# One transformer kernel's chunked recurrence: new positions for the last factors, the bonus, the convolution taps, and the ends of y and of the output product

**Trace summary.** How to read it: one execution, slowest core, us unless ns; L and a number is a source line. 1 busy time by engine, 2 the same in 40 slices (tenths; PEclk the granted TensorE clock), 3 DMA queues, 4 the chain that set the end, 5 groups by cost and what they waited for, 6 DMA issues and landing times.

```text
span 1703.3 us, 26805 instructions
## 1 busy us (share of the span) xinstructions
PE 1661.0 (98%) x10118; PEld 1357.3 (80%) x10118; DVE 945.9 (56%) x1389; ACT 433.5 (25%) x721; POOL 984.1 (58%) x596
## 2 busy tenths in 40 slices
PE   8999999999999999999999999998989999999998
PEld 6888888888766778888888877877868788888887
DVE  5665551226656356655662159977756666655103
ACT  4000000016867221111100131223353332333001
POOL 3666666767572376666677744601205576666674
PEclk9999999999999999999999989999999899999999
DMA  5444443323241134444443322210002222222332
GB/s 214 142 146 148 147 147 113 110 99 113 87 120 33 50 105 148 148 142 142 147 156 104 101 85 74 92 58 3 3 2 87 74 90 96 99 99 99 100 110 88
DMA packets 52112, 175.43 MB, mean 103 GB/s; under 512 B 6272, under 2 KB 8704, under 8 KB 51904
## 3 DMA queue, kind: packets, MB, share of 16 engines
q1 hardware_dynamic: 43056, 144.64, 25.4%
q10 hardware_dynamic: 8976, 29.63, 5.3%
HBM read 169.46 MB, written 2.10 MB: 101 GB/s over the span
## 4 chain that ended last, share of the span: by engine, by line
PE 93%; DVE 3%; ACT 2%; issue 1%; POOL 1%; DMA 0%; ACTq 0%; SPq 0%; DVEq 0%; POOLq 0%
PE banks L728 25%; PE banks L730 25%; PE banks L729 25%; PE banks L1197 4%; PE banks L1053 1%; PE banks L1026 1%; PE banks L760 1%; PE banks L1037 1%; PE banks L761 1%; PE banks L766 1%; PE banks L848 1%; PE banks L1023 1%; PE banks L1172 1%; PE banks L801 1%; PE banks L803 0%
## 5 line engine op out<-in xcount | busy, mean ns | idle before, releaser
L600 POOL TENSOR_TENSOR w_lo<-w_raw,w_hi 128x1024 fp32r<-128x1024 f32 x256 | 636.3, 2486 | 21.3
L598 POOL TENSOR_SCALAR w_hi<-w_raw 128x1024 fp32r<-128x1024 f32 x256 | 288.9, 1128 | 555.0 <-DMA w_raw<-in_slabs 475.4
L728 PE MATMUL banks<-h_hi,w_hi 128*128 128x512 f32 x1376 | 540.5, 393 | 0.7 <-POOL w_lo L600 0.6
L730 PE MATMUL banks<-h_hi,w_lo 128*128 128x512 f32 x1376 | 535.6, 389 | 0.0
L729 PE MATMUL banks<-h_lo,w_hi 128*128 128x512 f32 x1376 | 535.5, 389 | 0.0
L728 PEld LDWEIGHTS banks<-h_hi,w_hi 128*128 128x128 f32 x1376 | 258.3, 188 | 60.5 <-issue 6.0
L729 PEld LDWEIGHTS banks<-h_lo,w_hi 128*128 128x128 f32 x1376 | 258.3, 188 | 54.7 <-issue 1.7
L730 PEld LDWEIGHTS banks<-h_hi,w_lo 128*128 128x128 f32 x1376 | 258.3, 188 | 54.0
L728 PE MATMUL banks<-act_hi,w_hi 128*128 128x512 f32 (+1 forms) x550 | 209.6, 381 | 0.0
L729 PE MATMUL banks<-act_lo,w_hi 128*128 128x512 f32 (+1 forms) x550 | 209.3, 381 | 0.0
L730 PE MATMUL banks<-act_hi,w_lo 128*128 128x512 f32 (+1 forms) x550 | 209.3, 381 | 0.0
(11 more groups left out here) (389 smaller groups left out, 1841.2 us busy)
## 6 DMA issues: line engine op xcount, KB each, us to landing
w_raw<-in_slabs SPq DMA_DIRECT2D x260, 512.0 KB, 3.5
adaw<-in_ada ACTq DMA_DIRECT2D x48, 512.0 KB, 3.5
relb<-in_relb ACTq DMA_DIRECT2D x8, 256.0 KB, 3.0
out_y<-xT SPq DMA_DIRECT2D x16, 128.0 KB, 1.8
w_raw<-in_slabs SPq DMA_DIRECT2D x4, 256.0 KB, 5.3
xT<-in_x SPq DMA_DIRECT2D x1, 1024.0 KB, 9.3
block<-in_block ACTq DMA_DIRECT2D x1, 704.0 KB, 6.5
xT<-in_x SPq DMA_DIRECT2D x2, 256.0 KB, 3.8
```

The costliest lines, as they stand in the source:

```text
L598: nc.gpsimd.tensor_scalar(w_hi[:, r, :], w_raw[:, r, :], 1.0, 1.0, ALU.mult, ALU.mult).then_inc(S("w_hi"), 1)
L600: nc.gpsimd.tensor_tensor(w_lo[:, r, :], w_raw[:, r, :], w_hi[:, r, :], ALU.subtract).then_inc(S("w_split"), 1)
L728: mm(out, hi, rhs_hi, start=start, stop=False, skip_group_check=True)
L730: return mm(out, lo, rhs_hi, start=False, stop=stop, skip_group_check=True)
```

**Timings so far.**

| what | before |
|---|---|
| median of 3 runs | 1702.42 us |
| the profiled execution's own time, and its span | 1705.13 us, 1703.3 us |
| busy share of PE, DVE, ACT, POOL | 98%, 56%, 25%, 58% |
| first half of the recurrence, about 1129 to 1198 us: PE busy | 60.40 of 69 us |
| second half, 1198 to 1268 us: PE busy, granted clock | 63.60 of 70 us, 0.96 |
| granted TensorE clock, 1190 to 1195 and 1263 to 1267 us | 0.57, 0.50 |
| one pass of an `out2` product in the chain of work that ended last | 0.23 us |

**Reference program.**

```python
def wkv7_scan(r, decay, k, v, kk, a):          # 8 heads of 64
    def step(S, inp):
        r_t, w_t, k_t, v_t, kk_t, a_t = inp
        s_kk = jnp.einsum('bhij,bhj->bhi', S, kk_t)
        S = (S * w_t[:, :, None, :] - s_kk[..., None] * (a_t * kk_t)[:, :, None, :]
             + v_t[..., None] * k_t[:, :, None, :])
        return S, jnp.einsum('bhij,bhj->bhi', S, r_t)
    ...
def token_mix(h, ...):
    p = h @ w_in
    ...
    u = causal_dwconv(u * sigmoid(u_gate), conv_dw_w, conv_dw_b)      # 31 taps, 512 channels
    u = silu(layer_norm(u) * conv_ln_g + conv_ln_b)
    ...
    y = wkv7_scan(rh, decay, kh, vh, kk, a)
    y = layer_norm(y) * lnx_g + lnx_b                                 # per head
    bonus = sum(rh * kh * r_k, axis=-1) * vh
    y = (y + bonus) * g
    return concatenate([u, y], axis=-1) @ w_out
```

**Modification.** In the first half, the first transpose no longer stands behind the last projection's wait (two banks change places for it), both key squares are made before the recurrence, `bonus` of the first half follows the `tb` moves, `decays(1, 1)` stands ahead of the w and z moves, and `factors(1, 1)` and `bonus(1, 1)` stand ahead of the g moves and so of the states. The first half keeps 6 taps instead of 10, and the second has 18 instead of 14, differently placed. In both halves `end_y` is cut up by chunk, and a chunk's part is issued behind the state product of that chunk. In the second half `begin_y(1)` stands before `conv_stat`, two output tiles of the first half are split ahead of the states, and the `out2` product of the first four slabs takes its k blocks in the order 4, 5, 0 to 3, and, for all four slabs last, 6 and 7. Four parts of the plan take other banks.

```diff
             "rt2", "y2", "r5", "w+z", "g+rho", "hd", "y", "d"]
+MIX_ORDER = (4, 5, 0, 1, 2, 3, 6, 7)
...
             unit += len(parts)
+for name, banks in (("g", (2, 0)), ("rho", (2, 0)), ("y", (2, 3)), ("d", (4, 2))):
+    for g in range(2):
+        number, _, *rest = plan[1, name, g]
+        plan[1, name, g] = (number, banks[g], *rest)
+(a, b, *rest), (c, d, *_) = plan[0, "tk", 0], plan[0, "tb", 0]
+plan[0, "tk", 0], plan[0, "tb", 0] = (a, d, *rest), (c, b, *rest)
 return plan
...
 mW, mS, mZ, w_ = k_, v_, rk_a[half], rk_w[half]
 for g in range(2):
     ready("factors", g, half)
+    turned_over(k_, "tk", g, half)
     if half == 0 and g == 0:
         pe.wait_ge(S("in2_shifted"), 15)
-    turned_over(k_, "tk", g, half)
     turned_over(mZ, "tb", g, half)
...
 in_turn(1, w_pairs, "rho", half)
 in_turn(1, hd_pairs, "hd", half)
 begin_y(0, half)
+begin_y(1, half)
 if half:
     conv_stat()
-begin_y(1, half)
...
+    if c == 1:
+        pe.wait_ge(S("rk_turn_rho"), 12 * half + 12)
+        for g in range(2):
+            ready("rho", g, half)
+    for g in range(2):
+        end_y(c, g, half, r_, mHD if c == 1 else mS)
 for g in range(2):
     pe.wait_ge(S(f"rk_state{g}"), (NC - 2) * (half + 1))
-    ready("rho", g, half)
-    end_y(g, half, r_, mS)
+    end_y(NC - 1, g, half, r_, mS).then_inc(S(f"rk_mm{g}"), 1)
...
-def end_y(g, half, r_, mS):
-    pe.wait_ge(S("rk_turn_rho"), 12 * half + 12)
+def end_y(c, g, half, r_, state):
     b = RK_PLAN[half, "y", g][1]
-    for c in range(1, NC):
-        for e in range(2):
-            s = mHD if c == 1 else mS
-            last = mm(bank[b][CH * e:CH * e + CH, CH * c:CH * c + CH], block_of(s, by_feature, e, g, 0 if c == 1 else c),
-                      block_of(r_, by_feature, e, g, c), start=False, stop=True, skip_group_check=True)
-    last.then_inc(S(f"rk_mm{g}"), 1)
+    for e in range(2):
+        last = mm(bank[b][CH * e:CH * e + CH, CH * c:CH * c + CH], block_of(state, by_feature, e, g, 0 if c == 1 else c),
+                  block_of(r_, by_feature, e, g, c), start=False, stop=True, skip_group_check=True)
+    return last
...
 def conv_stat():
-    pe.wait_ge(S("rk_rho"), 4)
+    pe.wait_ge(S("rk_hd"), 4)
     pe.wait_ge(S("conv_sums"), 5)
     mm(conv_rs[:, :], const("mean512"), conv_power, start=True, stop=True).then_inc(S("conv_stat"), 1)
...
 values_turned(1)
 recurrence(1)
 centred(1)
+at = SLAB_AT["out2"]
+def mixed(m, ks, begins=False, ends=False):
+    return product(bank[m], at + m, (at + m) % RING, h_hi, h_lo, ks=ks, start=begins, stop=ends, at_slab=ks[0],
+                   wait_k=lambda k: pe.wait_ge(S("mix_split"), MIX_ORDER.index(k) + 1))
+for m in range(2):
+    mixed(m, (4, 5), begins=True)
 centred_sums(1)
-at = SLAB_AT["out2"]
+for m in range(2):
+    mixed(m, range(4))
 pe.wait_ge(S("rk_d"), 4)
+for m in (2, 3):
+    mixed(m, (4, 5), begins=True)
+    mixed(m, range(4))
 for m in range(NT):
-    product(bank[m], at + m, (at + m) % RING, h_hi, h_lo, ks=range(4), stop=False,
-            wait_k=(lambda k: pe.wait_ge(S("mix_split"), k + 1)) if m == 0 else None)
-for m in range(NT):
-    product(bank[m], at + m, (at + m) % RING, h_hi, h_lo, ks=range(4, 8), start=False, at_slab=4,
-            wait_k=(lambda k: pe.wait_ge(S("mix_split"), k + 1)) if m == 0 else None)\
-        .then_inc(S("slab_done"), 1)
+    mixed(m, (6, 7), ends=True).then_inc(S("slab_done"), 1)
 for m in range(4, KD - 1):
     pe.wait_ge(S("mid_a"), m - 3)
     product(bank[m % 4], at + m, (at + m) % RING, h_hi, h_lo).then_inc(S("slab_done"), 1)
...
     move("p1", mP, g, half)
 for g in range(2):
     move("x", mX, g, half)
-if half == 0:
-    key_square_of(1, 1)
 for g in range(2):
     move("q2", mQ, g, half)
 if half == 0:
...
         act.wait_ge(S("rk_" + ("r3" if lvl == 1 else "r4")), 2 * half + g + 1)
         move(f"rt{lvl}", mP, g, half)
         move(f"y{lvl}", mQ, g, half)
+if half == 0:
+    decays(1, 1)
 for g in range(2):
     move("w", mW, g, half)
     move("z", mZ, g, half)
-if half == 0:
-    decays(1, 1)
-else:
+if half:
     for j in range(4):
         act.wait_ge(S("conv_normed"), j + 1)
         f(conv_square[j], conv_out[:, j, :], ACT.Square).then_inc(S("conv_square"), 1)
...
     for g in range(2):
         if half == 0:
             act.wait_ge(S("rk_factors"), 2 + g + 1)
-        else:
-            for j in (2 * g, 2 * g + 1):
-                act.wait_ge(S("conv_normed"), 4 + j + 1)
-                f(conv_out[:, j, :], conv_out[:, j, :], ACT.Silu, bias=vec("conv_ln_b", j)).then_inc(S("conv_silu"), 1)
         move("y", y_of[half], g, half)
+    if half:
+        conv_silus(0, 2)
+def conv_silus(a, b):
+    for j in range(a, b):
+        act.wait_ge(S("conv_normed"), 4 + j + 1)
+        f(conv_out[:, j, :], conv_out[:, j, :], ACT.Silu, bias=vec("conv_ln_b", j)).then_inc(S("conv_silu"), 1)
 def values_turned(half):
     for g in range(2):
...
         decays(0, 1)
     if m == 13:
         key_square_of(1, 0)
+        key_square_of(1, 1)
 values_turned(0)
 recurrence(0)
 values_turned(1)
 recurrence(1)
 centred(1)
+conv_silus(2, 4)
 centred_rs(1)
...
     move("tk", half, g, lambda b: v.tensor_copy(rows(tokK, g), b))
     move("tb", half, g, lambda b: v.tensor_scalar(rows(tokB, g), b, -1.0, None, ALU.mult))
+if half == 0:
+    bonus(0, 0)
+    bonus(0, 1)
+else:
+    convolve(2)
 for g in range(2):
     move("ar", half, g, lambda b: masked(mAR, b, "niu", g))
     move("p0", half, g, lambda b: masked(mP, b, "np0", g))
...
 if half:
     first_r()
 if half == 0:
-    bonus(0, 0)
-    bonus(0, 1)
     prepare(1, 0)
 else:
     convolve(6)
...
     move("p2", half, g, lambda b: v.tensor_copy(rows(mP, g), b))
 if half == 0:
     key_floor(1)
-if half:
-    convolve(4)
 for g in range(2):
     dve.wait_ge(S("rk_r1"), n0 + g + 1)
     add_r("r2", g)
-convolve(3 if half else 4)
+    if half and g == 0:
+        convolve(1)
+convolve(1 if half else 2)
 for g in range(2):
     dve.wait_ge(S("rk_r2"), n0 + g + 1)
     add_r("r3", g)
 if half:
-    convolve_to(len(taps))
+    convolve(4)
 else:
+    convolve(2)
     key_scale(1, 0)
     key_scale(1, 1)
     factors(1, 0)
...
         prepare(1, 1)
     elif half == 0:
         bonus(1, 0)
-        convolve(6)
+        factors(1, 1)
+        convolve(2)
     elif lvl == 1:
+        convolve_to(len(taps))
         out(0)
     else:
         dve.wait_ge(S("second_mm"), 2)
         for j in range(4):
             v.tensor_tensor(conv_out[:, j, :], conv_out[:, j, :], bank[6][:, :], ALU.subtract)\
                 .then_inc(S("conv_normed"), 1)
+if half == 0:
+    bonus(1, 1)
 for g in range(2):
     move("g", half, g, lambda b: v.tensor_tensor(rows(mG, g), b, every_chunk(const("eye64")), ALU.add))
...
 for g in range(2):
     de = d_end[half][:, 8 * g:8 * g + 8].unsqueeze(2).to_broadcast([P, NC, CH])
     move("hd", half, g, lambda b: v.tensor_tensor(rows(mHD, g), b, de, ALU.mult))
-if half == 0:
-    bonus(1, 1)
+if half:
+    dve.wait_ge(S("rk_out"), 2)
+    for j in (4, 5):
+        mix_split(j)
 for c in range(1, NC - 1):
     for g in range(2):
         dve.wait_ge(S(f"rk_step{g}"), (NC - 2) * half + c)
...
-factors(1, 1)
 recurrence(1)
 for g in range(2):
     dve.wait_ge(S(f"rk_mm{g}"), RK_PLAN[1, "y", g][0])
...
     mix_split(j)
 out(1)
 dve.wait_ge(S("rk_out"), 4)
-for j in range(4, 8):
+for j in (6, 7):
     mix_split(j)
 dve.wait_ge(S("x_final"), 8)
```

More of the change, by code:

```diff
@@ L308, in build @@
         keys_of = [[mP[:, 0, :], mP[:, 1, :]], [silc_tiles[:, 1, :], tmp[:, 1, :]]]
-        key_square = [[tmp[:, 0, :], tmp[:, 1, :]], [tmp[:, 0, :], tmp[:, 0, :]]]
+        key_square = [[tmp[:, 0, :], tmp[:, 1, :]], [tmp[:, 0, :], tmp[:, 3, :]]]
         cum_of = [[(mO1[:, g, :], mO2[:, g, :]) for g in range(2)], [(tmp[:, 2 + g, :], tmp[:, 4, :]) for g in range(2)]]
@@ L333, in build @@
         bank = [bank_pair[i // 2][:, T * (i % 2):T * (i % 2) + T] for i in range(8)]
-        conv_rs = bank[RK_PLAN[1, "d", 1][1]]
+        conv_rs = bank[RK_PLAN[1, "hd", 1][1]]
         def vec(k, j=0, n=1):
@@ L1286, in centred @@
                     ready("y", g, half)
-                    if half and g:
-                        pe.wait_ge(S("conv_normed"), 8)
                     made_plain("d", const("center"), y_of[half], g, half)
@@ L1786, in key_square_of @@
                 if half:
-                    act.wait_ge(S("rk_kst"), 2 + g)
+                    act.wait_ge(S("rk_kst"), 2)
                 f(key_square[half][g], keys_of[half][g], ACT.Square).then_inc(S("rk_ksq"), 1)
@@ L2351, in factors, with mix_split @@
                 v.tensor_tensor(w_, kn_, before, ALU.mult).then_inc(S("rk_factors"), 1)
+            def mix_split(j):
+                src = conv_out[:, j, :] if j < 4 else rk_r[:, j - 4, :]
+                link(v.tensor_copy(h_hi[:, j, :], src))
+                v.tensor_tensor(h_lo[:, j, :], src, h_hi[:, j, :], ALU.subtract).then_inc(S("mix_split"), 1)
             def recurrence(half):
```

**After the run.** The kernel needs nearly the same time, 0.26% more.

The changed kernel takes 1706.22 us, the median of 20 runs (1701.09 to 1709.65), against 1701.46 us of the kernel before, also 20 runs (1699.49 to 1704.97). The ratio is 1.0026, with a 95% interval of 1.0020 to 1.0032: slower, by 3.4 to 5.4 us. 1700.8 us was forecast, and the range ended at 1705.5. The profiled execution of the changed kernel is the slowest of its 20, 1709.65 us, so its trace may show larger costs than a usual run has.

What follows compares the result with a forecast made beforehand. TensorE was taken to bound this stretch, idling between steps through VectorE and ScalarE. Terms -3.6 (first half), -1.9 (second half), +3.7 (pause), +1.0 and -0.8 (clock) summed to -1.6 us, giving 1700.8 us; range 1696.5 to 1705.5 us.

Steps and rivals of the forecast that it cites:

- The first half gains 3.6 us: First half: early key square removes a 0.78 us wait, free first transpose perhaps 0.4, cut-up end_y saves 2.4; together -3.6 us.
- The taps delay the second half's r5 by 1.5 us net: Second half: four taps before out(0) take 3.10 us; 0.56 us spare and r4 about 1.0 earlier leave r5 1.5 later.
- The slab ring costs a pause of 3.7 us: Output product: first slab ends only 4.1 us before the fourth, so TensorE idles about 3.7 us before the fifth slab.
- The clock: Clock drop after the slab pause costs an estimated 1.0 us on average; fuller state loops give back an estimated 0.8 us.
- The early begin_y and the splits ahead of the states cancel: Second half, before the states: the splits use up what the early begin_y gives, so no net change.
- end_y and the centring gain 3.4 us in the second half, and fuller loops 0.8 us: Second half: cut end_y saves 2.7 of 3.25 us, first two products filling ScalarE's centring 0.7; fuller state loops 0.8.
- The start: Kernel-before time the sum started from: 1702.42 us, to which -1.6 us was added, giving 1700.8 us.
- The slower way that the prediction named: Slab pause followed by 6 us at half clock, costing 3 us, and end_y pieces lengthening state loops by 2: 1705 us.

**Why the prediction was wrong.**

The main cause of the slowdown is that the change opens two new waits in front of TensorE. One is in front of the z product of the second half, because four convolution taps stand on VectorE between the r4 moves and out(0); it is 2.77 us long where 0.39 us was. The other is in front of the fifth slab of the output product, because the first slab of the ring of four ends too late to be replaced and split in time; it is 3.76 us long where there was almost none. The granted clock can fall to 0.50 behind either. Both were shown from both sides. With the four taps moved behind the r3 moves and nothing else, the changed kernel goes from a ratio of 1.0026 to 0.9989 against the kernel before, a difference of 6.3 us. With the first slab ended twelve passes sooner and nothing else, it goes to 0.9994, 5.4 us. Put alone into the kernel before, the late slab end costs 5.4 us (1.0032, from 1.0021 to 1.0043) and the four taps 3.2 us (1.0019, from 1.0010 to 1.0027). To take away either is enough to end the slowdown, so neither is the cause alone; the rest of the change gains, and the two together cost more than it gains. In the two traces the two waits and the clock behind them cost 10.4 us (2.4 and 2.9 at z, 3.8 and 1.3 at the slab), and the rest gains 7.8 us.

Step by step:

- **The first half gains 3.6 us: right.** In the traces it is 3.9 us. The first transposes and the key norms, which run without the 0.78 us wait, are 1.3 us shorter, and the state loop with end_y is 2.5 us shorter: end_y leaves 0.9 us behind the last state instead of 2.9 us, not 0.4, but the loop itself became 0.6 us shorter.
- **The taps delay the second half's r5 by 1.5 us net: right in mechanism and size.** The four taps take 3.11 us, and the second half up to z is 1.46 us longer than before, with the r3 moves' gain of 0.9 us already taken off.
- **The slab ring costs a pause of 3.7 us: right.** It is 3.76 us, and 3.85 us when this order was put alone into the kernel before.
- **The clock: the step that failed.** The sum charged 1.0 us for one fall, behind the slab pause, credited 0.8 us for fuller state loops, and put the clock behind the wait in front of z at nothing. That wait was seen only as time, not as idleness of TensorE. In the changed kernel's trace z takes 6.60 us against 3.71 us, 2.9 us lost at a clock of 0.50, and the fifth slab's passes start 0.43 us apart for some 3.5 us, 1.3 to 1.6 us lost. Moving the four taps alone won 6.3 us, of which the wait itself is 2.4 us (2.77 less 0.39). The same 2.77 us in front of z was met in four traces: z took 6.60, 5.36 and 5.38 us in three of them, all with the changed recurrence, and 3.71 us at a clock of 1.00 in the one of the kernel before with the taps added. Without the wait it took 3.71 us each time. So the fall is a risk that such a wait brings, worth 0 to 2.9 us in these traces, and not a fixed price; the 2.9 us are from the slowest of 20 executions. The Trainium skill, in "TensorE: Matmul & The Clock Gate", section "Part 1: The HAM clock gate", says that the clock is gated by how busy the engine has recently been, and that the moment at which it changes is not tied to the kernel and varies from run to run; the four traces agree.
- **The early begin_y and the splits ahead of the states cancel: wrong by 1.1 us.** The splits ended in time, at 1261.1 us, but begin_y(1) had a gap of 1.18 us inside it, put down to issue, which means that the profile shows nothing that it waited for. The same gap stood in the first half before (1.28 us). In the second half before, begin_y(1) stood behind conv_stat, which had waited 0.55 us, and ran without a gap; that its gap had been hidden behind that wait is likely, but no run shows it. With begin_y(1) ahead, conv_stat's product came only at 1260.83 us, and the first state update 3.25 us behind the hd moves instead of 2.12 us.
- **end_y and the centring gain 3.4 us in the second half, and fuller loops 0.8 us: right together.** They gain 4.1 us. The state loop and end_y run at a clock of 1.00, where before the same stretch had fallen to 0.50.
- **The start: a smaller miss.** The sum was taken from 1702.42 us, the median of three runs, where 20 runs gave 1701.46 us; this made the forecast 1 us higher, and so hid a part of the error. The durations were read from an execution of 1705.13 us, in which the clock stood at 0.50 for some 7 us from each state loop on; in the two other traces of kernels with the whole end_y it was some 3.5 us. So a usual execution has less to win back there than this trace showed.

Laid side by side, the forecast for the stretch from the first transpose to the next norm was -1.6 us, and the traces give -3.9 + 1.5 + 2.9 + 1.1 - 2.3 - 1.8 + 3.8 + 1.3 = +2.6 us. Of the 4.2 us between them 2.9 are the clock behind the wait for z and 1.1 the early begin_y. The slower way that the prediction named (6 us at half clock behind the pause, and state loops 2 us longer) is not what happened: the half clock behind the pause lasted some 3.5 us, and the second half's loop takes 0.72 us a step at full clock as before.

The two profiled executions differ by 4.5 us in all, 1.2 of them ahead of the recurrence and 0.8 behind the next norm, and the medians by 4.8 us. These remainders are within what single executions scatter, and were not traced further; how often the clock falls behind each wait was not counted either. Of the taps' 6.3 us, and their 3.2 us when added alone to the kernel before, it is therefore open how much is the clock. The other parts of the change, the four parts of the plan in other banks among them, were not run alone.

Two expectations fell as well. With the output product put back whole into its old order, the changed kernel was only 2 us faster (ratio 1.0013) and not 4.5; with the taps moved too, it was no faster than with the taps alone (0.9991 and 0.9989). The old order has no work for TensorE while ScalarE moves y, loads a table and makes two silus before d, so the sums waited 2.29 us and then ran partly at a low clock, 3.22 us instead of 1.97. The early products with two k blocks of the first half's output are thus worth keeping; only the late end of the first slab is not.

**What to carry to other kernels.**

Where weights go through a ring, count the time from the end of its first slab to the moment when its successor must be ready, and compare it with load plus split: work may be done in any order as long as one slab ends early. Filler work on a helper engine belongs ahead of an operation that waits anyway (here VectorE was idle for 2.87 us one step earlier), not ahead of one that the main engine waits for. And price a new wait in front of TensorE of 2.3 us or more, the shortest behind which the clock fell here, as its length plus, with some probability, the work behind it at half clock (0 to 2.9 us in these traces); a change that adds several such waits should carry that term for each.

**What the runs showed of the hardware.**

The granted clock fell behind a TensorE wait of 2.3 to 3.9 us in eight of the nine cases traced around the change (waits of 2.29 us twice, 2.77 us in three of four, 3.76, 3.78 and 3.85 us), with passes of the slabs 0.43 us apart instead of 0.23 us for some 3 us; behind the new wait of 1.25 us it stayed at 1.00. One and the same wait of 2.77 us was followed by z products of 6.60, 5.36, 5.38 and 3.71 us: in the first the clock stood at 0.50 from 1243.0 to 1249.7 us, in the next two for about half of that. The clock also fell to 0.50 during the state loops of small matmuls with waits of 0.2 us between them, in all six loops of the three traces of kernels with the whole end_y. With its pieces in the loop it fell in one loop of ten, in the first half of the changed kernel's trace, where the mean from 1192 to 1196 us is 0.61. Whether this comes from the waits in the loop or, in the first half, from the gap of 1.0 to 1.3 us just ahead of it was not separated. A table load of 1.28 us on ScalarE, harmless at 1260.6 us before, where ScalarE then waited for its input until 1264.4 us, came at 1267.7 us, in the middle of the centring, when the silus were put behind the y moves.
